# Block 3 of a three-block kernel: two narrow weight sections in one of 64 columns, and the turned output ahead of the next tile's decay

**Profiler page.** The page is one execution under the profiler, slowest core; times in us unless marked ns, Lnnn a source line. Parts: engine busy times, 40 slices in busy tenths (PEclk is TensorE's granted clock), DMA queues, the critical chain, the costliest instruction groups (busy, mean ns, idle before and its releaser), DMA issues. The chain is left out here.

```text
span 3770.6 us, 50313 instructions
## 1 busy us (share of the span) xinstructions
PE 3544.3 (94%) x21152; PEld 2961.6 (79%) x21152; DVE 1660.4 (44%) x2995; ACT 1105.1 (29%) x2028; POOL 843.8 (22%) x824
## 2 busy tenths in 40 slices
PE   8999988889889989899999999999899999899999
PEld 4898766778667567678999999989877787696789
DVE  4643544552668588424333333335543435113431
ACT  3113233431433332234221221224243322231330
POOL 3221100232211021126211111114411122222451
PEclk9999998999879999999999999999999999899999
DMA  6111211312001112135211111112121111111342
GB/s 227 39 44 55 63 56 59 118 59 54 18 24 36 33 54 59 53 95 184 73 47 55 45 45 45 45 47 68 35 56 54 40 45 38 43 51 51 107 151 101
DMA packets 253575, 242.83 MB, mean 64 GB/s; under 512 B 12947, under 2 KB 202531, under 8 KB 253349
## 3 DMA queue, kind: packets, MB, share of 16 engines
q1 hardware_dynamic: 239524, 214.44, 19.2%
q10 hardware_dynamic: 13824, 25.17, 1.8%
HBM read 201.82 MB, written 37.75 MB: 64 GB/s over the span
## 5 line engine op out<-in xcount | busy, mean ns | idle before, releaser
L357 PE MATMUL pg<-t,t 128*128 128x256 f32 (+2 forms) x9912 | 1893.3, 345 | 50.0 <-ACT t L1349 11.5
L357 PEld LDWEIGHTS pg<-t,t 128*128 128x128 f32 (+1 forms) x9912 | 1502.5, 192 | 310.1 <-issue 76.9
L490 POOL TENSOR_TENSOR t<-t,t 128x512 fp32r<-128x512 f32 x330 | 430.8, 1331 | 1529.4 <-ACT t L479 1529.4
L357 PE MATMUL pg<-t 128*128 128x256 f32 (+5 forms) x4098 | 684.1, 325 | 7.1 <-ACT t L2776 2.9
L357 PEld LDWEIGHTS pg<-t 128*128 128x128 f32 (+2 forms) x4098 | 584.3, 192 | 82.0 <-issue 19.5
L357 PE MATMUL po<-t 128*128 128x64 f32 (+5 forms) x2694 | 394.5, 297 | 10.1 <-DVE t L3147 3.5
L357 PEld LDWEIGHTS po<-t 128*128 128x128 f32 (+2 forms) x2694 | 366.0, 193 | 47.5 <-issue 19.2
L369 PE MATMUL pg<-t 128*128 128x128 f32 x1160 | 181.5, 287 | 136.8 <-DVE t L2567 28.9
L357 PE MATMUL po<-t,t 128*128 128x512 f32 (+2 forms) x1512 | 299.0, 349 | 2.7 <-DVE t L822 1.8
L369 PEld LDWEIGHTS pg<-t 128*128 128x128 f32 x1160 | 137.2, 146 | 188.3 <-issue 66.0
L357 PEld LDWEIGHTS po<-t,t 128*128 128x128 f32 (+1 forms) x1512 | 235.1, 189 | 44.3 <-issue 7.7
(11 more groups left out here) (387 smaller groups left out, 2654.7 us busy)
## 6 DMA issues: line engine op xcount, KB each, us to landing
t<-in_w_in_dram SPq DMA_DIRECT2D x130, 512.0 KB, 4.2
t<-in_w_ff_dram SPq DMA_DIRECT2D x32, 1024.0 KB, 5.4
gates_between<-t ACTq DMA_DIRECT2D x96, 256.0 KB, 2.2
t<-gates_between SPq DMA_DIRECT2D x96, 256.0 KB, 2.9
t<-in_w_ada_dram SPq DMA_DIRECT2D x12, 1024.0 KB, 11.4
t<-in_tb_dram SPq DMA_DIRECT2D x32, 288.0 KB, 2.7
t<-in_x_dram SPq DMA_DIRECT2D x16, 512.0 KB, 6.4
t<-in_tb_dram SPq DMA_DIRECT2D x32, 256.0 KB, 2.7
```

What stands on the lines that cost most here:

```text
L357: ins = T.e.matmul(out, a, b, start=start and i == 0, stop=stop and i == n - 1, skip_group_check=True)
L490: G.e.tensor_tensor(p.low[:, i, x], p.raw[:, i, x], p.high[:, i, x].bitcast(F32), ALU.subtract).then_inc(*(G.give(p.s_wlow) if part == m - ...
```

**Timings so far.**

| | us |
|---|---|
| median of 3 runs | 3780.72 (3777.24 to 3782.64) |
| the profiled execution, its own time | 3771.92 |
| its span, first to last instruction | 3770.6 |
| PE busy in it | 3544.3 (94%) |
| DVE, ACT, POOL busy | 1660.4, 1105.1, 843.8 |
| mean granted PE clock | 0.969 of full |

**Task.**

```python
proj = h @ w_in
(aq, ak, av, ag, gq, gk, gv, gg, gdown, sxbc, sdt, sz, mg) = jnp.split(proj, split_points, axis=-1)
...
gate_logit = (gdown @ gla_w_gate_up + gla_b_gate)        # gdown: 16 columns, 2816..2831 of w_in
...
dt = jax.nn.softplus(sdt + ssd_dt_bias)                  # sdt: 8 columns, 3856..3863 of w_in
y_c = ssd_scan(xh, dt, a_head, sb, sc)                   # recurrence in chunks of 64 rows
y_c = gated_group_rms_norm(y_c + xh * ssd_D, sz, ssd_out_norm, 2)
...
merged = jnp.sum(gates * u, axis=2)
return x + merged @ w_out
```

**Patch.** The host lays the 16 columns of `gdown` and the 8 of `sdt` side by side in one block of 64 columns (0 to 15 and 32 to 39, zeros elsewhere) behind the small vectors, and the section `dt` multiplies by all 64. Its output has the low rank on partitions 0 to 15 and the steps on partitions 32 to 39, so every tile of the steps moves to those partitions, and ACT reads both out. The section `low` and its two read-outs go. `gv0` and `gv1` are the two chunks that are announced. In `pe_ssd` and `act_ssd`, `turned(t-1)` stands ahead of `front(t+1)`. `pool_first_rest` works in halves of 512 columns, and for its first two rows rests for two gate steps after each half. Three of GLA's state buffers move.

```diff
@@ Chunk.__init__
-        self.src, self.kt, self.cols, self.slots = src.rearrange("(k p) c -> p k c", p=128), kt, cols, slots
+        self.src = src if len(src.shape) == 3 else src.rearrange("(k p) c -> p k c", p=128)
+        self.kt, self.cols, self.slots = kt, cols, slots
@@ setup
+    p.few = p.a["vec"][:, n:n + 64 * KT].rearrange("p (k c) -> p k c", c=64)
-    p.sp.e.dma_start(p.vt[:, :], p.a["vec"]).then_inc(p.t_vec[0], 16)
+    p.sp.e.dma_start(p.vt[:, :], p.a["vec"][:, 0:n]).then_inc(p.t_vec[0], 16)
@@ pool_first_rest
-def pool_first_rest(B, G, rows, n=0):
+def pool_first_rest(B, G, rows, n=0, gap=0):
     br = B.order[n]
     for k in rows:
         G.wait_ge(*B.s_high.at(n * B.kt + k + 1))
-        G.e.tensor_tensor(B.low[br][k], B.y[br][k], B.high[br][k].bitcast(F32), ALU.subtract).then_inc(*G.give(B.s_rest))
-    yield
+        for x in (slice(0, 512), slice(512, 1024)):
+            G.e.tensor_tensor(B.low[br][k][:, x], B.y[br][k][:, x], B.high[br][k][:, x].bitcast(F32), ALU.subtract
+                              ).then_inc(*(G.give(B.s_rest) if x.start else G.step()))
+            if gap:
+                yield from rest(gap)
+    if not gap:
+        yield
@@ block3
-        p.announce(s.win[:, 2816:2832], KT, 16)
-        p.announce(s.win[:, 1792:2048], KT, 256)
+        for c0 in (1792, 2048):
+            p.announce(s.win[:, c0:c0 + 256], KT, 256)
...
-                                                          pool_first_rest(B, two["G"], range(2)),
+                                                          pool_first_rest(B, two["G"], range(2), gap=2),
@@ ssd_setup (the tiles of the steps, from partitions 0:8 to 32:40)
-    d.acs = take(S)[0:8, :]
+    d.acs = take(S)[32:40, :]
...
+    s.low = s.rest[0:16, 11520:12544]
@@ pe_ssd_prepare
-    yield from pe_split_T(p, d, T, "dt", win[:, 3856:3864], 8, s.th)
+    yield from pe_split_T(p, d, T, "dt", p.few, 64, s.th)
@@ pe_ssd, front
-                     [(p.ident[0:8, h:h + 1].broadcast_to([8, 128]), d.acs[:, tl])])
+                     [(p.ident[32:40, 32 + h:33 + h].broadcast_to([8, 128]), d.acs[:, tl])])
@@ pe_ssd, tile t
         yield
+        if t:
+            turned(t - 1)
         if t + 1 < NT:
             yield from front(t + 1)
         d.U["y_in", t].close()
         d.U["y_state", t].close()
         yield
-        if t:
-            turned(t - 1)
         yield
@@ act_ssd_prepare
         A.wait_ge(*u.full)
-        a.activation(d.x[:, hs], u.x[0:8, :], ACT.Identity, bias=d.col[:, 0:1]).then_inc(*A.free(u))
+        a.activation(s.low[:, hs], u.x[0:16, :], ACT.Copy).then_inc(*A.step())
+        a.activation(d.x[:, hs], u.x[32:40, :], ACT.Identity, bias=d.col[:, 0:1]).then_inc(*A.free(u))
@@ gla_setup
-    g.st = [take(2, 128) for _ in range(4)]
-    g.gdT, g.seg = g.qd[0:16, 0:1, :], take(S)
+    g.gdT, g.seg = s.low.unsqueeze(1), take(S)
...
+    g.st = [take(2, 128), *(s.rest[:, q:q + 256].rearrange("p (a b) -> p a b", b=128) for q in (11520, 11776, 12032))]
@@ pe_gla_prepare
-    run(pe_split_T(p, g, T, "low", win[:, 2816:2832], 16, s.th))
...
-                T.wait_ge(*g.U["low", 0, q].free)
+                T.wait_ge(*s.d.U["dt", 0, q].free)
@@ dve_gla_prepare
-    u = g.U["low", 0, 0]
-    V.wait_ge(*u.full)
-    v.tensor_copy(half(g.gdT, 0, 0), u.x[0:16, :]).then_inc(*V.free(u))
@@ act_gla_prepare
-    closed(p, A, act_splits)
-    u = g.U["low", 0, 1]
-    A.wait_ge(*u.full)
-    a.activation(half(g.gdT, 0, 1), u.x[0:16, :], ACT.Copy).then_inc(*A.free(u))
-    closed(p, A, act_splits)
@@ pool_gla_prepare
-    for _ in range(18):
+    for _ in range(16):
         closed(p, G, pool_splits)
```

More of the change, by code:

```diff
@@ L419, in pe_split_T @@
         n = min(128, cols - c * 128)
-        w = p.chunk(src[:, c * 128:c * 128 + n], KT, n)
+        w = p.chunk(src if len(src.shape) == 3 else src[:, c * 128:c * 128 + n], KT, n)
         for q in range(2):
@@ L2033, in host_vec @@
         rows.append(np.asarray(inp[n]).reshape(int(c), 128))
-    return np.ascontiguousarray(np.concatenate(rows, 0).T)
+    few = np.zeros((KT, 128, 64), np.float32)
+    win = np.asarray(inp["w_in_3"])[0]
+    few[:, :, 0:16] = win[:, 2816:2832].reshape(KT, 128, 16)
+    few[:, :, 32:40] = win[:, 3856:3864].reshape(KT, 128, 8)
+    return np.ascontiguousarray(np.concatenate([np.concatenate(rows, 0).T, few.transpose(1, 0, 2).reshape(128, -1)], 1))
 def first2(p):
@@ L3848, in ssd_setup @@
     d.gb = take(512)
-    d.acs = take(S)[0:8, :]
-    d.seg = d.dcy[0][0:8, :, :].rearrange("p a b -> p (a b)")
+    d.acs = take(S)[32:40, :]
+    d.seg = d.dcy[0][32:40, :, :].rearrange("p a b -> p (a b)")
     d.msk = take(128)
@@ L3856, in ssd_setup @@
     d.eens, d.naks = [[sm[:, q:q + 8] for q in qs] for qs in ((240, 248), (256, 264))]
-    d.col = sm[0:8, 272:274]
+    s.low = s.rest[0:16, 11520:12544]
+    d.col = sm[32:40, 272:274]
     d.cvx = [d.dcy[i].rearrange("p h c -> p (h c)") for i in range(2)]
-    d.x, d.l = d.raw[0][0:8, :], d.raw[1][0:8, :]
+    d.x, d.l = d.raw[0][32:40, :], d.raw[1][32:40, :]
     d.t_c = [p.expect(f"v{i}") for i in range(4)]
@@ L3896, in pe_ssd_prepare @@
             ins = T.e.transpose(u.x[:, q * 64 + t * 8:q * 64 + t * 8 + 8], r[:, t * 128:t * 128 + 128],
-                                p.ident[0:8, 0:8])
+                                p.ident[32:40, 32:40])
     ins.then_inc(*T.fill(u))
@@ L4032, in dve_ssd_prepare @@
     v.memset(d.seg[:, 0:S:64], 0.0).then_inc(*V.step())
-    yield from on_split_T(p, d, "dt", 8, V, nothing)
+    yield from on_split_T(p, d, "dt", 64, V, nothing)
     V.wait_ge(*d.s_exp.at(1))
@@ L4168, in dt @@
         A.wait_ge(*u.full)
-        a.activation(d.x[:, hs], u.x[0:8, :], ACT.Identity, bias=d.col[:, 0:1]).then_inc(*A.free(u))
+        a.activation(s.low[:, hs], u.x[0:16, :], ACT.Copy).then_inc(*A.step())
+        a.activation(d.x[:, hs], u.x[32:40, :], ACT.Identity, bias=d.col[:, 0:1]).then_inc(*A.free(u))
         A.own()
         a.activation(d.l[:, hs], d.x[:, hs], ACT.Copy).then_inc(*A.step())
-    yield from on_split_T(p, d, "dt", 8, A, dt, act_splits)
+    yield from on_split_T(p, d, "dt", 64, A, dt, act_splits)
     A.own()
@@ L4256, in pool_ssd_prepare @@
         yield from on_split_T(p, d, f"sx{tile}", 128, G, nothing, pool_splits)
-    yield from on_split_T(p, d, "dt", 8, G, nothing, pool_splits)
+    yield from on_split_T(p, d, "dt", 64, G, nothing, pool_splits)
     for ch in range(2):
```

**Forecast.** PE, busy 94% of the span, bounds the kernel, so time is won only in its work, waits and clock. Terms sum to -36.8 us: 3771.92 to 3735.1 profiled, forecast 3744 as a median; range 3736 to 3752, widened to 3731 to 3760.

**Outcome.** The kernel now needs 1.0% less time.

The changed kernel took 3742.57 us (median of 4 runs, 3737.38 to 3746.06), the kernel before 3780.26 beside it (4 runs): ratio 0.990, 95% interval 0.9882 to 0.9917, so 1% faster. The forecast was 3744, and the time lies inside the range. The profiled execution took 3737.38 us against 3771.92: 34.5 us less, where the sum had 36.8 (the one after lies 5.2 us under the median of its runs, the one before 8.8).

The account below looks back on a forecast made before the run.

Parts of the forecast that it names:

- The section low: End of SSD: its 48 matmuls and the low clock behind the idle time go; -13.5 us, bounds -11.2 and -13.7.
- dt with 64 columns: Section dt: nothing on PE, one more ACT copy ahead of z0's split; +0.6 us, bounds 0 and +1.3.
- the far end: Decay at partitions 32 to 39: weight loads no longer running ahead, 2.2 us a tile, held for the high side.
- The turn: SSD tiles: turn ahead of decay ends the wait for L4126, dips kept, 20.4 us a tile; -6.7, bounds -2 and -13.
- Rival 1: The clock comes back: with the waits gone the dips go too; 3737 us, chance 0.12.
- Rival 2: The wait moves: a loop through DVE keeps tiles at 21.5 us, half the tail's 5.6 stays; 3754 us, chance 0.15.
- Rival 3: Taken back later: GLA or the products wait for weights or stored gates; about 3778 us, chance 0.07.
- Rival 4: Slower: SSD's decay behind the turn, costly once the norm comes over 7.0 us after kv; 3790 us, chance 0.04.
- The end of SSD: Last turn: gv0's earlier split ends PE's 5.99 us idle time but for 0.4 us; -5.6, bounds -3 and -6.
- gv1: gv1's start: own slots end the 5.57 us wait, half the clock loss goes; -7.1 us, bounds -5 and -8.2.
- GLA's rest: GLA tile 4: one half row ahead of the root, 3.5 of 5.68 us wait go; -4.5, bounds -2.3 and -5.5.

Follow-up runs that it names:

- experiment 4: The changed kernel with only gv0's split put back by two, to where it stood before, behind the last tile's decay on GpSimd; 3754.70 us (one run).
- experiment 1: The kernel before with only the turn moved ahead of the decay; 3769.87 us (8 runs), ratio 0.997.
- experiment 5: The changed kernel with gv1's early announce taken back and its loads in the same slots as gv0's; 3741.94 us (one run).
- Experiment 7: The changed kernel with POOL's four half rows put behind tile 4's root and a wait for DVE's norm; 3733.74 us (4 runs), ratio 0.9881.
- experiment 2: The changed kernel with the turn put back behind the decay; 3757.50 us (6 runs), ratio 0.9943.
- experiment 8: The changed kernel with ACT splitting z0's tile ahead of dt's read-out; 3739.79 us (4 runs), ratio 0.9898.
- experiment 3: The changed kernel with the turn back behind the decay and gv0's split put back late too; 3752.34 us (one run).

**Why the prediction was right.**

**The section low.** Right: -13.6 against -13.5. The idle time ahead of it went, so gv0 does not inherit its low clock: gv0's first 24 matmuls take 3.10 us, and 4.73 in experiment 4, where the idle time is back.

**dt with 64 columns.** The wait before z0 was forecast at 3.5 us and is 3.64. Not foreseen: behind the 2.86 us before the granted clock stayed at 1.00, behind 3.64 us it is 0.79, which costs 1.5 us more between z0 and z1. Against that, a dip of 1.3 us ahead of kv(0) has gone, so that the stretch came near its forecast by luck (+0.9 against +0.6). The decay at partitions 32 to 39 takes 2.04 us (2.05 before), so the far end held for it, 2.2 us a tile, did not come. The row that the forecast took nothing from did not bear this out: kv's 0.14 us a matmul is more than the decay's 0.13, not "no more", and kv streams twice the columns.

**The turn.** Right in mechanism and size: six waits of 0.69 us, no wait at the turn, a tile at 19.4 us without a dip and 20.9 with one, four dips in six tiles, 20.43 us in the mean against 20.4. (Six times -1.1 is -6.6; the forecast wrote -6.7.)

**Rival 1** falls for these tiles: with no wait over 0.69 us left, four tiles of six still have their dip, and PE is busy throughout it, as in the stretch behind the decay. In tile 6 the window from the turn and the decay on reads (8.00 us, PE busy for 8.00, clock 0.79):

```profile
3191.00:3199.00 8.00, 8.00 (x40) 6.71 (x39) 3.91 (x5) 4.85 (x13) 5.00 (x4) 0.79 0.08 33
```

The same holds at gv1, where the clock is 0.62 behind the 16-row up matmuls without idle time. The Trainium skill, TensorE: Matmul & The Clock Gate, section Why this matters for your kernels, warns of idle gaps between bursts; that rule covers the dips that follow the waits at z0 and in GLA here, and not these. **Rival 2** falls with experiment 1, in which the wait through DVE goes once the turn is moved. **Rivals 3 and 4** did not show: PE's list of waits names no load, and in tile 6 the norm ends 5.5 us after kv, where the turn stands 6.9 us after it.

**The end of SSD and gv1.** Right (-6.0 against -5.6, -7.7 against -7.1), and by the causes given: experiments 4 and 5 bring back one wait each. The forecast kept half of the low clock at gv1, 1.5 us, and it came: 0.62 for 4.5 us, 1.7 us lost, where it was 0.58 for 6.8 us. Of the 7.7 us, 5.57 are the wait, 1.2 the up matmuls, whose last ones ran slow before, and 0.9 gv1's first three tiles.

**GLA's rest: the step that failed.** Its term was -4.5, from "3.5 us of PE's 5.68 us go, and about half of the clock loss behind them", with 2 us of wait left (by these figures, 3.5 and half of 1.5, it should have been about -4.25). Measured were -0.4 us in the tile itself and -0.9 to the end of the span, less than the least that the forecast allowed for (-2.3); the wait is 5.21. The order on POOL came as forecast, and the half row ahead of the root costs the 2.15 us left for it. The error is what comes behind it: "The other halves run behind that root" was taken as free, but behind the root is where DVE's norm runs, and beside POOL's subtractions its three steps take 2.94 us longer. Experiment 7 shows it by moving the half rows alone: the norm is back at 0.69 us a step and the wait gone. The Trainium skill, SBUF — State Buffer, section SBUF: two separate sides, says that a GpSimd instruction that reads SBUF and a VectorE instruction with two SBUF inputs exclude each other for the whole instruction. The trace agrees in kind, since both engines slow down (DVE from 0.69 us to 1.63 and more, POOL's half rows from 1.25 us to up to 1.71); in size a step is 1.67 to 1.78 us from one to the next, less than 0.69 and 1.25 us added up (1.25 is a half row alone, 4.98 / 4). The rule was not weighed in the forecast.

The sum came out within 3 us all the same: the miss of 3.6 us in GLA is met partly by gv1 and the end of SSD, each about half a microsecond better than forecast. That the median then met the forecast to 1.4 us is luck: the profiled gain was 2.3 us short of the sum, and the profiled execution lay 5.2 us under its median, where the forecast had carried over 8.8.

**What to carry to other kernels.**

Where a recurrence passes through several engines, look for the one bank or engine that closes the loop and ask whether the step that needs it can run where the resource is free anyway; here that was worth 6.5 us in six tiles, with no work removed. When a piece of GpSimd work is moved out from ahead of a critical step, look at what VectorE does where it lands: two 128x512 operations that both read SBUF are not free beside each other. And a part of a change can depend on another: the earlier split of gv0 lengthened a tile by 1.9 to 3.4 us without the moved turn, and by nothing with it.

**What the runs showed of the hardware.**

- A VectorE 128x512 product with both operands in SBUF takes 0.69 us alone and 1.63 to 1.74 beside GpSimd subtractions of 128x512. GpSimd's three pieces then take 4.60 us together in place of 3.74 (3 x 1.25). In the SSD stage the like was 1.57 (experiment 2) and 1.83 us (changed kernel).
- The clock behind a wait of PE: at z0 1.00 behind 2.86 us and behind 1.70 (experiment 8), 0.79 behind 3.64; in GLA 0.50 behind 5.21.
- The clock also falls with PE fully busy: 0.62 over 4.5 us behind the 16-row up matmuls, and 0.92 over a tile with 8-row decay matmuls in it, in four tiles of six. What makes the other two tiles keep 1.00 was not found.
- A dip of the clock that falls ahead of a wait costs nothing (tiles of 21.6 us with and without it, in the kernel before) and one that falls behind it costs its whole 1.6 us (23.1 to 23.2 us, experiments 2 and 3).
